# Expert gate and up weights: one 2 MB transfer each in place of two 1 MB transfers

**Trace summary.** One profiled execution on the slowest core, in us unless ns is written; L12 is line 12 of the kernel. 1 busy time (PEld: TensorE's weight loads), 2 busy tenths in 40 slices (PEclk: granted clock), 3 DMA queues, 4 the chain that ended last, 5 costly groups with the idle time before them and its releaser, 6 DMA issues.

```text
span 2729.6 us, 28364 instructions
## 1 busy us (share of the span) xinstructions
PE 2353.8 (86%) x10389; PEld 1804.5 (66%) x10390; DVE 1722.8 (63%) x1921; ACT 1221.7 (45%) x1242; POOL 3.6 (0%) x16
## 2 busy tenths in 40 slices
PE   3797989676999994979875999999999999998694
PEld 1496746434788883966543787878778787876472
DVE  0323355436777776334446688888888888886584
ACT  0312333204222224234312577767677777765462
POOL 0000000000000000000000000000000000000000
PEclk8798578587999997976567999999999999999897
DMA  8522045011222221310002699999999999997592
GB/s 313 183 92 75 1 170 200 0 46 47 93 93 92 92 72 42 105 62 1 0 16 92 216 368 340 368 348 365 349 351 362 347 367 349 365 349 275 193 355 81
DMA packets 241572, 521.39 MB, mean 191 GB/s; under 512 B 11268, under 2 KB 46808, under 8 KB 241368
## 3 DMA queue, kind: packets, MB, share of 16 engines
q1 hardware_dynamic: 237360, 512.14, 53.0%
q10 hardware_dynamic: 4136, 8.22, 0.9%
HBM read 519.27 MB, written 1.05 MB: 191 GB/s over the span
## 4 chain that ended last, share of the span: by engine, by line
PE 79%; DVE 10%; ACT 4%; DMA 4%; issue 2%; ACTq 1%; DVEq 0%; SPq 0%
PE bank L2022 8%; PE bank L2023 8%; PE bank L2024 8%; PE bank L303 6%; PE bank L306 5%; PE bank L307 5%; PE bank L2051 4%; PE bank L2052 4%; PE bank L2053 4%; PE bank L1903 3%; PE bank L1743 2%; DMA GW<-in_w_ada_dram 2%; PE bank L1609 2%; PE bank L1785 1%; PE bank L1988 1%
## 5 line engine op out<-in xcount | busy, mean ns | idle before, releaser
L2023 PE MATMUL bank<-GW_hi_lo,SC_hi_lo 128*128 128x512 f32 x1008 | 399.2, 396 | 0.0
L1443 DVE TENSOR_TENSOR GW_hi_lo<-GW,HT_hi_lo 128x2048 fp32r<-128x2048 f32 x126 | 287.6, 2290 | 59.7 <-ACT HT_hi_lo L673 58.2
L307 PE MATMUL bank<-SC_hi_lo,HT_hi_lo 128*128 128x512 f32 (+4 forms) x736 | 274.3, 373 | 0.0
L673 ACT ACTIVATE HT_hi_lo<-GW 128x2048 fp32r<-128x2048 f32 x126 | 241.3, 1918 | 71.5 <-DMA GW<-in_moe_w_gu_dram 63.7
L2023 PEld LDWEIGHTS bank<-GW_hi_lo,SC_hi_lo 128*128 128x128 f32 x1008 | 190.6, 189 | 43.1 <-issue 1.7
L2022 PE MATMUL bank<-HT_hi_lo,SC_hi_lo 128*128 128x512 f32 x504 | 202.1, 401 | 13.5 <-DVE SC_hi_lo L1469 5.9
L2024 PE MATMUL bank<-HT_hi_lo,SC_hi_lo 128*128 128x512 f32 x504 | 200.9, 399 | 0.0
L2052 PE MATMUL bank<-DW_hi_lo,SC_hi_lo 128*128 128x512 f32 x504 | 199.7, 396 | 0.0
L1449 DVE TENSOR_TENSOR DW_hi_lo<-DW,LNR_hi_lo 128x2048 fp32r<-128x2048 f32 x63 | 144.4, 2292 | 51.8 <-ACT LNR_hi_lo L678 51.7
L1449 DVE TENSOR_TENSOR DW_hi_lo<-DW,SC_hi_lo 128x2048 fp32r<-128x2048 f32 x63 | 144.4, 2292 | 27.7 <-ACT SC_hi_lo L678 27.7
L1443 DVE TENSOR_TENSOR GW_hi_lo<-GW,SC_hi_lo 128x2048 fp32r<-128x2048 f32 x63 | 144.4, 2292 | 26.9 <-ACT SC_hi_lo L673 26.8
(11 more groups left out here) (318 smaller groups left out, 4695.3 us busy)
## 6 DMA issues: line engine op xcount, KB each, us to landing
GW<-in_moe_w_gu_dram SPq DMA_DIRECT2D x252, 1024.0 KB, 5.2
DW<-in_moe_w_down_dram SPq DMA_DIRECT2D x126, 1024.0 KB, 5.0
GW<-in_w_ada_dram SPq DMA_DIRECT2D x96, 512.0 KB, 6.0
GW<-in_ffn_w_gu_dram SPq DMA_DIRECT2D x44, 512.0 KB, 4.7
GW<-in_w_in_dram SPq DMA_DIRECT2D x40, 436.0 KB, 4.1
DW<-in_ffn_w_down_dram SPq DMA_DIRECT2D x11, 1024.0 KB, 4.9
GW<-in_w_out_dram SPq DMA_DIRECT2D x16, 512.0 KB, 4.7
GW<-in_w_in_dram SPq DMA_DIRECT2D x8, 428.0 KB, 4.1
```

Source lines behind the costliest of these rows:

```text
L307: out.append(nc.tensor.matmul(dst, ll, rh, start=False, stop=kt == KT - 1))
L673: A(e_hi(w, 4 * h, 4 * WC), view(*e_raw(w, 4 * h, 4 * WC)), ACT.Copy).then_inc(sm(f"ehi_{w}"), 1)
L1443: V.tensor_tensor(rview(*at), view(*at), e_hi(w, 4 * h, 4 * WC).bitcast(F32), ALU.subtract).then_inc(sm(f"elo_{w}"), 1)
L2023: mm(dst, xh, e_lo(w, kt), start=False, stop=False)
```

**Starting point.**

| what | value |
|---|---|
| time, median of 3 | 2735.29 us (2722.13 to 2746.22) |
| profiled execution, its own time | 2731.43 us |
| profiled execution, its span | 2729.6 us |
| granted TensorE clock, mean of the span | 0.883 |
| TensorE matmul busy | 2353.8 us (86%) |
| VectorE busy | 1722.8 us (63%) |
| ScalarE busy | 1221.7 us (45%) |
| chain of waits that ended last, on TensorE | 79% |
| read from HBM | 519.27 MB |
| gate and up loads | 252 of 1024.0 KB |
| down loads | 126 of 1024.0 KB |

**Reference program.**

```python
def moe_swiglu(h, w_router, b_router, w_gu, w_down):
    ...
    def expert_block(args):
        xblk, e = args
        g, u = jnp.split(xblk @ w_gu[e], 2, axis=-1)
        return (jax.nn.silu(g) * u) @ w_down[e]
    ...
```

**Modification.** Each of gate and up is loaded by one transfer of 1024 rows in place of two of 512. Its wait is that for the whole product that read the buffer, where the first half waited for half of that product. Both copies of ScalarE now wait for the one transfer. The signal that TensorE gave at half of each product is gone. The down loads, the arithmetic and the order of work on every engine stay as they were.

```diff
             def load_gate_up(kk, e, c):
 
                 for g, w in enumerate(GATE_UP):
-                    for h in range(2):
-                        if not (isinstance(kk, int) and kk == 0):
-                            sp.wait_ge(sm(f"e_{w}" if h else f"e_{w}_half"), kk)
-                        v = gu[bass.ds(e * D + 512 * h, 512), :].rearrange("(k p) n -> p k n", p=P)
-                        sp.dma_start(view(GW, (g * KT + 4 * h) * WC, (WC, 4), (1, EH)),
-                                     v[:, :, g * D_EX + c * EH:g * D_EX + (c + 1) * EH]).then_inc(e_loaded[w, h], 16)
+                    if not (isinstance(kk, int) and kk == 0):
+                        sp.wait_ge(sm(f"e_{w}"), kk)
+                    v = gu[bass.ds(e * D, D), :].rearrange("(k p) n -> p k n", p=P)
+                    sp.dma_start(view(GW, g * KT * WC, (WC, KT), (1, EH)),
+                                 v[:, :, g * D_EX + c * EH:g * D_EX + (c + 1) * EH]).then_inc(e_loaded[w, 0], 16)
...
             def expert_hi(w, h, kk):
 
-                act.wait_ge(e_loaded[w, h], kk * 16 + (e_before[w] + 16))
+                act.wait_ge(e_loaded[w, 0], kk * 16 + (e_before[w] + 16))
                 A(e_hi(w, 4 * h, 4 * WC), view(*e_raw(w, 4 * h, 4 * WC)), ACT.Copy).then_inc(sm(f"ehi_{w}"), 1)
...
                         ins = mm(dst, xl, e_hi(w, kt), start=False, stop=kt == KT - 1)
-                        if kt == 3:
-                            ins.then_inc(sm(f"e_{w}_half"), 1)
                     ins.then_inc(sm(f"e_{w}"), 1)
```

**Forecast.** The prediction took TensorE to set the pace in the chunk stage, the DMA engines just behind. Some 1.2 us per chunk times roughly 58 chunks gave 70 us, less a little: 2800 us, range 2750 to 2860 us.

**Outcome.** The edit cost 4.6% of the run time.

The change makes the kernel slower: 2856.4 us (2851.76 to 2867.55, 4 runs) against 2731.29 us (4 runs beside it). The ratio is 1.0458, with a 95% interval of 1.0401 to 1.0516, some 125 us. The profiled execution has a span of 2856.0 us against 2729.6 us.

A forecast was written before the change was run, and what follows sets the result against it.

The forecast's parts named there:

- the spare time: Chunk stage, path to the down product: the hidden rest is done at 1969.47 us, leaving only 1.6 us to spare.
- Direction and mechanism: Chunk stage: up weights asked late, landing after 7.8 to 8.1 us; path of 19.7 us, 2.5 us over a chunk.
- The loss of an ordinary chunk: Chunk stage: a late step leaves the next one slack, on average half, some 1.2 us per chunk.
- times roughly 58 chunks: Chunk stage: 1.2 us per chunk over roughly 58 chunks is 70 us, less a little for faster transfers.
- The strongest way to the other side: Chunk stage: 2 MB lands in under 7 us, rests run closer, time stays at 2735 us; within 1%: chance 0.15.

**Why the prediction was right in kind and too small in size.**

**Main cause.** On its face the change is one of transfer size, but size had no part in the loss that these runs can show: with two transfers of 1 MB, asked for and used at the same moments as the merged one, the kernel took 2864.9 us against 2856.4 us with the 2 MB transfers (and 2731.29 us before). What cost was the timing that one transfer forces. The weights are asked for only when the whole product has read their buffer (the late ask), and no part of them can be used until all of them have landed (the joint landing). The late ask alone gave 2796.63 us and the joint landing alone 2763.37 us (2732.34 us before, on the same chip): +64 and +31 us, 95 together, where both at once give +125 us (2 MB transfers) and +133 us (1 MB transfers). The profiled executions say it more sharply, since they leave out what lies ahead of the expert chunks: 56 and 23 us apart, 119 us together. In an ordinary chunk each alone is partly covered by the spare time, which can be spent only once.

**Direction and mechanism, right.** The prediction said that the up weights would be asked for late, land after about 7.9 us instead of 5.2, and then have one copy and five steps of VectorE in a row behind them, so that the down product comes late by more than the 1.6 us to spare. The trace of the changed kernel has the landing at 7.9 us and 19.4 us from the ask to the down product, where 19.7 us were forecast. Moving the hidden rest ahead of one down rest on VectorE took away the down product's wait on it (33.2 us of the matmuls in a stretch of 860 us, none of them after the move), which shows that this order ended last in ordinary chunks.

**The loss of an ordinary chunk, nearly right.** The prediction said that a late step gives half of its delay back to the next, which leaves 1.2 us per chunk. It came out at 1.4 us in the mean (18.6 against 17.2 us). The half follows from the loop. If one down product starts late by d, the ask behind it is late too, and the next down product is late by 2.6 - d, where 2.6 us are the 19.4 us from ask to down product, plus the 0.33 us between the start of a down product and the ask before the change, less the 17.13 us of a chunk. The mean is 1.3 us, an estimate from these rows.

**The step that failed: "times roughly 58 chunks".** The prediction multiplied the 1.2 us of an ordinary chunk by about 58 chunks, 70 us in all, where 125 us were measured. It took every chunk for an ordinary one. Of the 55 steps from one chunk to the next in the main passes (seven chunks for each of eight experts) only 40 are, and these cost 56 us. The seven chunks in which a new expert begins lost 5.3 us each and the seven behind them 1.7 us each, 48 us in all, and the prediction had no term for them. Another 14 us went to the further pass and the step to it. The measured time still fell inside the stated range, 4 us below its upper end of 2860 us; that was luck, since no term of the sum stood for these losses. At a change of expert ScalarE and VectorE split the next expert's tokens behind the two gate halves, and so behind the 2 MB landing. TensorE idled there for 2.5 to 3.9 us, and each time its granted clock fell to the lower level for 3.4 or 6.8 us. In one of the two longer cases the mean clock of the next product was 0.64 and the product took 8.39 us in place of 5.6; in the five shorter ones it took some 1.5 us longer. With the tokens split ahead of the gate halves, and nothing else changed, the kernel took 2823.84 us in place of 2856.4 us, the clock fell at no change of expert, and the ordinary chunks did not change. By the Trainium skill, "TensorE: Matmul & The Clock Gate", Part 1, the clock gate has two states, and an idle engine falls back to the 1.2 GHz one; by that rule the trace of the changed kernel agrees, since in the main passes the clock fell once at each of the seven changes of expert and nowhere else. What could have warned was the path of the gate weights, from their ask to the end of the product that reads them: it was never costed, neither here nor in the ordinary chunk. In the kernel with the hidden rest moved ahead, where it ended last, it takes 17.8 us, which is above the 17.13 us that TensorE needs.

**The strongest way to the other side** was that the 2 MB transfer lands in under 7 us. It did not occur; the landing took 7.6 us at the least.

**The size of a transfer.** The Trainium skill, "DMA: Bandwidth & Descriptors", Rules for kernel authors, asks for at least 1 MiB per transfer for the highest bandwidth. Both versions satisfy that, and the two kernels with equal timing and different sizes agree with it: 321 GB/s in 860 us of the chunk stage with 1 MB transfers and with 2 MB. The same rules say to issue a transfer early and wait for it late; one merged transfer does the opposite at both ends, and here that is what was paid for.

**What to carry to other kernels.**

Where a buffer is refilled while the rest of the pipeline runs, the unit of a transfer is also the unit in which the buffer is given back and in which the data can first be used; merge transfers only if the spare time on every path from "read to the end" to "ready again" covers both delays together. Cost that loop for each buffer, not only for the one with the least spare time, and cost the rare step (here the change of expert) beside the ordinary one. A pause of TensorE can cost more than its length: here the clock fell at each pause of 2.5 to 3.9 us, and the next product took 1.5 to 2.8 us longer.

**What was not expected of the hardware.**

With the transfers still of 1 MB, asking for both halves of a weight at one moment, when the whole product had read it, made the transfers behind them late: the down weights landed 7.0 us after their issue in place of 5.0 us, with the same sizes, and successive megabytes landed 2.5 to 2.7 us apart, about 400 GB/s (1.05 MB in 2.6 us), above the 356 GB/s that the kernel before reached in the mean of the stage. In this kernel (2796.63 us) that is what held the down product back in ordinary chunks, while the first half of the up weights landed 5.1 us after its ask, as before.

In the changed kernel a pause of TensorE of 3.43 us at a change of expert came with a stretch at the lower clock that added 8.39 - 5.6 = 2.8 us to one product; the pauses of 0.7 to 1.5 us ahead of the down products left the clock at full speed. Between the two it was not decided by the length of the pause alone. With only the late ask or only the joint landing, the thirteen pauses of 1.7 to 2.7 us at changes of expert came with a fall of the clock in six cases and without one in seven.
